# Moving the cache page loads of a hybrid decoder step from GpSimd's queue to SyncE's

## The chip, the cores and the metric

One Trainium2 chip, one core of it. The metric is the device time of one execution in microseconds (us), measured over several runs; the profile is of one further execution.

## What is computed

One inference step of a two-layer decoder trunk on 512 prompt tokens and 32 sample tokens (8 sequences of 4 new tokens, each with 512 cached keys in pages of 128). Each layer projects its input, feeds one half of the columns to a state-space mixer and the other half to sparse attention, joins both in an output projection, and ends with a dense (layer 0) or an expert (layer 1) feed-forward network. The parts that the change touches, cut to their core:

```python
def trunk_layer(x, ...):
    u, q, k, v, q_idx, k_idx, w_idx = split_columns(x @ w_in)
    ssm_out, ... = s5_mixer(u, ...)            # scan, GELU, then z = y @ w_glu (the gated linear unit)
    attn_out = attend(q, k, v, q_idx, w_idx, k_idx)
    mixed = concatenate([ssm_out, attn_out]) @ w_out
    x = layer_norm(ALPHA * x + mixed, ...)

def sample_attention(...):
    kidx_past = cache_kidx[page_table]         # 8 sequences x 4 pages
    idx = top_k(indexer_scores(q_idx, w_idx, kidx_past + new))
    # softmax(q . cache_k[page_table]) over the chosen keys, times cache_v[page_table]
```

The page table is an input, so the place of a page is known only when the kernel runs.

## The kernel before

Tokens stand as columns (544 of them, `T`), features on the 128 partitions. Each engine has an instruction list of its own, written out by hand, and they are ordered by semaphores alone. A DMA is issued by an engine's queue, and a wait in that queue holds up all that comes after it in the list.

**Weights.** SyncE (SP) issues nearly all weight tiles, in the order in which TensorE (PE) uses them, into `ring`, a ring of `RING` = 6 slots. `load(n, cols, src)` (its DMA is L347) fills the slot of tile n; from the sixth on it first waits until PE has begun tile n - 5 (`jobs_begun` at least n - RING + 2), by which the slot's last user is done. On PE a `job` waits for its tile (`w_loaded`) and multiplies it in `product` (its matmul is L569). A layer's tiles are: 15 of `w_in` (the last is `w_v`), 8 of `w_glu`, 8 of `w_out`, 8 of `w_ple`, and then the feed-forward blocks. The five tiles m = 0 to 4 of `w_glu` can be loaded while PE is still at the end of the input projection; tile m = 5 waits for the first `w_glu` job to begin.

**Pages.** GpSimd (POOL) issues the scattered transfers of the state-space mixer (L447, L459 to L461), the way back of its output (`y_in`, L463), and then the pages of the sample tokens. `load_pages` is a loop of 16 rounds (L466); a round reads a page number out of SBUF into a register (L467, `value_load`) and issues one DMA of 64 KB for each kind (L469). Sequences 0 to 3 are group r = 0, sequences 4 to 7 are r = 1. A layer calls it four times: index pages r = 0, key and value pages r = 0, index pages r = 1 (after `yd_ready`, since their place in `cat` is in use until then), key and value pages r = 1 (after the fourth `pv_ready`, since they lie in `PT`, the transposed probabilities of the prompt's attention, whose last use that signals). Between the last two calls it stores the new keys and values (L477 to L480).

**What PE does around it.** The prompt's attention goes over four blocks of 128 queries; in the last, the index scores of the sample tokens are made from the index pages (L746). After the last block PE waits for the same fourth `pv_ready`, and runs the eight `w_glu` jobs, while VectorE (DVE) searches the sample tokens' top 129 keys with MAX8 and MATCH_REPLACE8 (L1288, L1289) and puts the products of the gated unit (`glu`, L1518) in between, at rounds 9, 12 and 15 and after the end (L1522 makes the mask, `nosel_ready`). After the jobs PE waits until all its accumulators are empty, and makes the sample tokens' logits for r = 0 and then r = 1 (L788 to L793; each waits for its `pages_kv`, 32 DMAs). DVE and ACT make the softmax (L1526 to L1533), PE transposes it (L797, L798) and multiplies it with the value pages (L804, L805). When both groups are copied into `cat`, `w_out` begins (L569 again).

Of the kernel before, what the change touches and what calls it, by code (L numbers as in the profile page):

```python
# [18 lines left out]
NQT = SEQ // 128  # L19
# [3 lines left out]
NPOOL = NB * NPG + (NB * NPG + 3) // 4  # L23
# [8 lines left out]
RING = 6  # L32
# [19 lines left out]
def build(nc, io):  # L52
# [3 lines left out]
    with ctx:  # L56
        def sb(name, shape, dt=fp32):
            return ctx.enter_context(nc.sbuf_tensor(name, shape, dt))

        def sem(name):  # L60
            return ctx.enter_context(nc.semaphore(name))
# [15 lines left out]
        ptab = sb("ptab", [1, NB * NPG], i32)  # L77
# [71 lines left out]
        pgs = {0: (pgK, pgV, pgI)}  # L149
# [77 lines left out]
        consts_in, rel_in, ln_in = sem("consts_in"), sem("rel_in"), sem("ln_in")  # L227
# [13 lines left out]
        y_out, y_in, yd_ready, gelu_ready = sem("y_out"), sem("y_in"), sem("yd_ready"), sem("gelu_ready")  # L241
# [4 lines left out]
        pt_mm, pt_ready, pv_mm, pv_ready = sem("pt_mm"), sem("pt_ready"), sem("pv_mm"), sem("pv_ready")  # L246
        pages_kv = [sem("pages_kv0"), sem("pages_kv1")]
        pages_in = [sem("index_pages0"), sem("index_pages1")]
# [31 lines left out]
        def experts(l):  # L280
            return 2 if l == 0 else NE

        def first_block(l):
            return 0 if l == 0 else 2
# [52 lines left out]
        @block.sync  # L337
        def _(sp):
            for kc in range(KC):
                sp.dma_start(x[:, kc, :], io["x_t"][:, kc, :]).then_inc(x_in[kc], 16)  # L340
            sp.dma_start(lnp[:, :, :], io["ln_p"]).then_inc(ln_in, 16)

            def load(n, cols, src):

                if n >= RING:
                    sp.wait_ge(jobs_begun, n - RING + 2)
                sp.dma_start(ring[:, n % RING, 0:cols], src).then_inc(w_loaded[n % RING], 16)  # L347

            for l in range(L):
                n = JOBS[l]  # L350
                for m in range(WIN_T - 1):
                    load(n + m, 1024, io["w_in_t"][l, m])
                load(n + WIN_T - 1, KC * 136, io["w_v_t"][l])
                n += WIN_T
                for m in range(8):
                    load(n + m, 512, io["w_glu_t"][l, m])
                for m in range(8):
                    load(n + 8 + m, 1024, io["w_out_t"][l, m])
                for m in range(8):
                    load(n + 16 + m, 1280, io["w_ple_t"][l, m])  # L360
                n += 24
                def blocks(n, first, count):
                    with sp.Fori(0, count) as e:
                        blk = e + first
                        for k in range(BLOCK_JOBS):
                            sp.wait_ge(jobs_begun, e * BLOCK_JOBS + (n + k - RING + 2))
                            if k < 2 * FT:
                                src, cols = io["w_gu_t"][bass.ds(blk, 1), k, :, :], 1024
                            else:
                                src, cols = io["w_dn_t"][bass.ds(blk, 1), k - 2 * FT, :, :], SLOT  # L370
                            sp.dma_start(ring[:, (n + k) % RING, 0:cols],
                                         src.rearrange("o p c -> p (o c)")).then_inc(w_loaded[(n + k) % RING], 16)

                if l == 0:
                    blocks(n, first_block(l), experts(l))
                else:
                    sp.wait_ge(eid_ready, 1)
                    with sp.Fori(0, NE) as e:
                        blk = sp.value_load(eid[0:1, bass.ds(e, 1)], min_val=0, max_val=NE - 1) + first_block(l)
                        for k in range(BLOCK_JOBS):  # L380
                            sp.wait_ge(jobs_begun, e * BLOCK_JOBS + (n + k - RING + 2))
                            if k < 2 * FT:
                                src, cols = io["w_gu_t"][bass.ds(blk, 1), k, :, :], 1024
                            else:
                                src, cols = io["w_dn_t"][bass.ds(blk, 1), k - 2 * FT, :, :], SLOT
                            sp.dma_start(ring[:, (n + k) % RING, 0:cols],
                                         src.rearrange("o p c -> p (o c)")).then_inc(w_loaded[(n + k) % RING], 16)
                    sp.wait_ge(flag_ready, 1)
                    left = sp.value_load(flag[0:1, 0:1], min_val=0, max_val=2 * T)
                    with sp.If(left > 0):  # L390
                        blocks(n + BLOCK_JOBS * NE, first_block(l), NE)
            for kc in range(KC):
                sp.wait_ge(x_ready, KC * 2 * L + kc + 1)
                sp.dma_start(io["o_y"][:, kc, :], x[:, kc, :]).then_inc(y_stored, 16)
            sp.wait_ge(y_stored, 16 * KC)
# [3 lines left out]
        def _(pool):  # L399
# [16 lines left out]
            for l in range(L):  # L416
# [24 lines left out]
                for hf in range(2):  # L441
# [3 lines left out]
                    for s in range(CH):  # L445
                        r = CH - 1 - s
# [15 lines left out]
                pool.wait_ge(y_out, 16 * 12 * 2 * (l + 1))  # L462
                pool.dma_start(cat[:, 0:4, :], ydram.ap().rearrange("(k p) c -> p k c", p=128)).then_inc(y_in, 16)  # L463

                def load_pages(r, kinds, done):
                    with pool.Fori(0, 16) as i:  # L466
                        pg = pool.value_load(ptab[0:1, bass.ds(i + 16 * r, 1)], min_val=0, max_val=NPOOL - 1)  # L467
                        for dst, src in kinds:
                            pool.dma_start(dst[:, bass.ds(i, 1), :],  # L469
                                           src[l, bass.ds(pg, 1), :, :].rearrange("o p c -> p o c")).then_inc(done, 16)  # L470

                load_pages(0, ((pgs[0][2], io["c_i"]),), pages_in[0])
                load_pages(0, ((pgs[0][0], io["c_k"]), (pgs[0][1], io["c_v"])), pages_kv[0])
                pool.wait_ge(yd_ready, l + 1)
                load_pages(1, ((pgs[1][2], io["c_i"]),), pages_in[1])
                pool.wait_ge(tok_ready, 2 * l + 2)
                pool.dma_start(io["o_k"][l], kn[:, :]).then_inc(stored, 16)  # L477
                pool.dma_start(io["o_v"][l, :, 0:NQT, :], vtok[:, 0:NQT, :]).then_inc(stored, 16)
                pool.dma_start(io["o_v"][l, 0:NS, NQT, :], vtok[0:NS, NQT, :]).then_inc(stored, 16)
                pool.dma_start(io["o_ki"][l], kin[0:64, :]).then_inc(stored, 16)  # L480
                pool.wait_ge(pv_ready, NQT * (l + 1))
                load_pages(1, ((pgs[1][0], io["c_k"]), (pgs[1][1], io["c_v"])), pages_kv[1])

                pool.wait_ge(spv_ready, 2 * l + 2)
                pool.dma_start(pt[:, :, :], io["p_t"][l]).then_inc(pt_in, 16)
                if l == 0:
# [39 lines left out]
            for e in range(NE):  # L526
# [10 lines left out]
                dst, more = ys.ap()[BASE[e]:BASE[e] + CAPS[e], :], rows_of(e)[1]  # L537
# [1326 lines left out]
```

## Time and profile before

| | |
|---|---|
| median of 3 runs | 2388.24 us (2387.0 to 2398.16) |
| the profiled execution | 2391.08 us |
| its span on the core | 2389.4 us |
| PE matmul busy | 2054.8 us (86%), 11270 instructions |
| DVE busy | 699.0 us (29%) |
| ACT busy | 384.8 us (16%) |
| POOL busy | 239.3 us (10%) |

The span goes from the first to the last instruction that the profiler saw. Busy shares are averages over stages with quite different limits, so the stage around the change has to be read by itself. The chain of work is followed back from the last instruction; names such as POOLq are an engine's sequencer.

### The profile page before, as it was taken

The numbers are of one execution on the slowest core, as the hardware profiler recorded it, in microseconds if no ns is written. First come the engines' busy times: TensorE is split into PE (matmuls) and PEld (weight loads), VectorE is DVE, ScalarE is ACT, GpSimd is POOL, SyncE is SP. The second block draws the span as 40 slices with busy tenths as digits, with TensorE's granted clock in tenths as the row PEclk, the third lists the DMA queues.
The fourth block names the chain that finished last, engine by engine and source line by source line (L and its number), as shares of the span: only waits on it lengthen the run. The fifth ranks groups of instructions, "written<-read, shape, count | busy, mean of one in ns | idle before, by whom it ended". The sixth has DMA issues, their size and how long they took to land.

```text
span 2389.4 us, 29051 instructions
## 1 busy us (share of the span) xinstructions
PE 2054.8 (86%) x11270; PEld 1717.0 (72%) x11272; DVE 699.0 (29%) x1844; ACT 384.8 (16%) x821; POOL 239.3 (10%) x430
## 2 busy tenths in 40 slices
PE   7994546898999999998995555897999999999983
PEld 5774423677888888886874422686899999999982
DVE  2068786222100010002166777313300000000005
ACT  3121253102000000001212244103010011000012
POOL 0202341200000000000202240200100000000000
PEclk8996568699999999999996566787999999999995
DMA  3612211241122212221512210220446777778762
GB/s 123 185 32 30 55 60 31 94 146 51 62 71 83 76 58 76 81 70 35 115 40 27 49 53 21 93 80 12 155 155 221 248 270 253 259 272 277 273 248 82
DMA packets 77724, 275.94 MB, mean 115 GB/s; under 512 B 12948, under 2 KB 13684, under 8 KB 77408
## 3 DMA queue, kind: packets, MB, share of 16 engines
q1 hardware_dynamic: 56880, 216.40, 26.8%
q0 software_dynamic: 20720, 57.77, 9.1%
q8 instruction: 93, 1.52, 0.3%
q14 instruction: 31, 0.25, 0.0%
HBM read 246.57 MB, written 25.18 MB: 114 GB/s over the span
## 4 chain that ended last, share of the span: by engine, by line
PE 78%; DVE 11%; issue 4%; ACT 3%; DMA 2%; POOLq 1%; POOL 1%; DVEq 0%; ACTq 0%; SPq 0%
PE pair L569 42%; PE pair L937 22%; PE pair L591 3%; DVE phase L1289 3%; DVE phase L1288 2%; PE pair L804 1%; PE pair L721 1%; PE pair L731 1%; PE pair L672 1%; DVE phase L1259 1%; POOLq L467 1%; PE pair L821 1%; PE pair L929 1%; PE pair L718 1%; PE pair L890 1%
## 5 line engine op out<-in xcount | busy, mean ns | idle before, releaser
L569 PE MATMUL pair<-x_res,ring 128*128 128x272 f32 (+3 forms) x2944 | 689.7, 397 | 21.9 <-ACT x_res L1005 19.7
L569 PEld LDWEIGHTS pair<-x_res,ring 128*128 128x128 f32 (+1 forms) x2944 | 559.1, 190 | 149.1 <-issue 27.7
L937 PE MATMUL pair<-phase,ring 128*128 128x136 f32 (+5 forms) x4224 | 539.6, 290 | 9.7 <-issue 8.1
L937 PEld LDWEIGHTS pair<-phase,ring 128*128 128x128 f32 x4224 | 536.7, 191 | 11.8 <-issue 10.1
L569 PE MATMUL pair<-phase,ring 128*128 128x272 f32 x832 | 193.7, 393 | 2.4 <-DVE mark L1654 2.4
L569 PEld LDWEIGHTS pair<-phase,ring 128*128 128x128 f32 x832 | 157.9, 190 | 35.6 <-issue 3.2
L1680 DVE TENSOR_TENSOR phase<-sg,pair 128x136 f32<-128x136 f32 (+5 forms) x88 | 27.2, 309 | 363.6 <-ACT sg L1206 363.6
L569 PE MATMUL pair<-cat,ring 128*128 128x272 f32 x512 | 122.3, 403 | 1.8 <-ACT cat L1151 1.8
L569 PEld LDWEIGHTS pair<-cat,ring 128*128 128x128 f32 x512 | 100.1, 196 | 23.4 <-ACT cat L1151 2.1
L1651 DVE TENSOR_TENSOR phase<-sg,pair 128x544 f32<-128x544 f32 x22 | 15.9, 722 | 304.4 <-PE pair L569 304.4
L1206 ACT ACTIVATE sg<-pair 128x136 f32<-128x136 f32 (+5 forms) x88 | 25.9, 294 | 328.4 <-PE pair L937 328.4
L1288 DVE MAX8 phase<-phase 128x8 f32<-128x256 f32 (+3 forms) x128 | 76.4, 597 | 4.0
L1183 ACT ACTIVATE sg<-pair 128x544 f32<-128x544 f32 x22 | 13.7, 624 | 381.6 <-PE pair L569 381.6
L760 PE MATMUL pair<-cst,phase 128*128 128x128 f32 x160 | 31.6, 364 | 50.1 <-ACT phase L1108 49.1
L1289 DVE MATCH_REPLACE8 phase<-phase 128x256 f32<-128x256 f32 (+3 forms) x128 | 74.3, 581 | 0.0
L760 PEld LDWEIGHTS pair<-cst,phase 128*128 128x128 f32 x160 | 24.6, 187 | 60.7 <-ACT phase L1108 55.1
L421 POOL DMA_DIRECT2D phase<-ssm_t x2 | 1.1, 560 | 662.4 <-ACT x_res L1005 662.4
L1683 DVE COPY phase<-pair 128x272 f32<-128x272 f32 (+5 forms) x32 | 14.9, 467 | 170.5 <-PE pair L937 170.5
L718 PE MATMUL pair<-phase 128*128 128x128 bf16 (+3 forms) x62 | 19.2, 405 | 52.0 <-DVE phase L1451 47.6
L569 PE MATMUL pair<-acc,ring 128*128 128x272 f32 x256 | 59.1, 393 | 2.6 <-issue 2.6
L997 ACT ACTIVATE cat<-acc 128x544 f32<-128x544 f32 x32 | 20.3, 657 | 254.4 <-DVE acc L1256 254.4
L692 PE MATMUL pair<-phase 128*128 128x72 f32 x128 | 28.4, 423 | 35.7 <-DMA phase<-cat 35.7
(363 smaller groups left out, 1849.9 us busy)
## 6 DMA issues: line engine op xcount, KB each, us to landing
ring<-w_gu_t SPq DMA_DIRECT2D x220, 512.0 KB, 4.2
ring<-w_dn_t SPq DMA_DIRECT2D x80, 704.0 KB, 5.4
ring<-w_in_t SPq DMA_DIRECT2D x28, 512.0 KB, 4.2
ring<-w_ple_t SPq DMA_DIRECT2D x16, 640.0 KB, 3.9
ring<-w_out_t SPq DMA_DIRECT2D x16, 512.0 KB, 3.9
gathered_x<-phase POOLq DMA_DIRECT2D x9, 512.0 KB, 8.5
ring<-w_glu_t SPq DMA_DIRECT2D x16, 256.0 KB, 2.6
phase<-c_k POOLq DMA_DIRECT2D x64, 64.0 KB, 2.1
```

The source lines that it names most:

```text
L467: pg = pool.value_load(ptab[0:1, bass.ds(i + 16 * r, 1)], min_val=0, max_val=NPOOL - 1)
L569: last = mm(pair[s][0:rows, 512 * half:512 * half + b - a], w(kc), rhs(kc)[:, a:b], start=(i == 0), stop=(i == len(kcs) - 1))
L591: last = mm(o, ones[:, :], t(kc)[:, T // 2 * h:T // 2 * h + T // 2], start=(kc == tiles[0]), stop=(kc == tiles[-1]))
L672: last = mm(pair[2 + a][0:GC, 128 * e:128 * e + 128], Bb[k][lo:lo + 64, e], CP[k][lo:lo + 64, e, 0:CH].rearrange("p m c -> p (m c)"), star ...
L692: mm(y_at(e, a), toep[:, HP * a + e, :], U[:, HG * hf + 2 * e + a, 0:CW], start=(e % 6 == 0), stop=False, skip_group_check=True)
L718: mm(o[g], negid, hide, start=True, stop=False)
L760: last = nc.tensor.transpose(bank(6 + npt % 2)[:, 128 * i:128 * i + 128], Lg[:, 4 * g + i, 128 * kt:128 * kt + 128], ident)
L937: last = mm(pair[s][:, 512 * j:512 * j + CAPS[e]], w[:, 128 * kc:128 * kc + 128], src[:, kc, :], start=(kc == 0), stop=(kc == kn_ - 1))
L1206: A(sg[:, i % 2, 0:CAPS[e]], pair[s][:, 0:CAPS[e]], ACT.Silu).then_inc(silu_ready, 1)
L1288: link(V.max(eight, src))
L1289: link(V.match_replace(work[:, 0:n], eight, src, GONE))
L1680: V.tensor_tensor(hidg[e][:, i, :], sg[:, i % 2, 0:CAPS[e]], pair[s][:, 512:512 + CAPS[e]], ALU.mult).then_inc(emptied[s], 1)
```

## The change

The loop `load_pages` and its four calls leave GpSimd's list and stand in SyncE's, between `w_glu` tiles m = 4 and m = 5. The waits that stood before the calls go with them, with two that GpSimd had passed already (`consts_in`, for the page table, and `y_out`). The stores L477 to L480 keep their place in GpSimd's list, now straight after `y_in`.

```diff
--- before.py
+++ after.py
@@ -352,7 +352,25 @@
                     load(n + m, 1024, io["w_in_t"][l, m])
                 load(n + WIN_T - 1, KC * 136, io["w_v_t"][l])
                 n += WIN_T
-                for m in range(8):
+                for m in range(RING - 1):
+                    load(n + m, 512, io["w_glu_t"][l, m])
+
+                def load_pages(r, kinds, done):
+                    with sp.Fori(0, 16) as i:
+                        pg = sp.value_load(ptab[0:1, bass.ds(i + 16 * r, 1)], min_val=0, max_val=NPOOL - 1)
+                        for dst, src in kinds:
+                            sp.dma_start(dst[:, bass.ds(i, 1), :],
+                                         src[l, bass.ds(pg, 1), :, :].rearrange("o p c -> p o c")).then_inc(done, 16)
+
+                sp.wait_ge(consts_in, 80)
+                sp.wait_ge(y_out, 16 * 12 * 2 * (l + 1))
+                load_pages(0, ((pgs[0][2], io["c_i"]),), pages_in[0])
+                load_pages(0, ((pgs[0][0], io["c_k"]), (pgs[0][1], io["c_v"])), pages_kv[0])
+                sp.wait_ge(yd_ready, l + 1)
+                load_pages(1, ((pgs[1][2], io["c_i"]),), pages_in[1])
+                sp.wait_ge(pv_ready, NQT * (l + 1))
+                load_pages(1, ((pgs[1][0], io["c_k"]), (pgs[1][1], io["c_v"])), pages_kv[1])
+                for m in range(RING - 1, 8):
                     load(n + m, 512, io["w_glu_t"][l, m])
                 for m in range(8):
                     load(n + 8 + m, 1024, io["w_out_t"][l, m])
@@ -462,25 +480,11 @@
                 pool.wait_ge(y_out, 16 * 12 * 2 * (l + 1))
                 pool.dma_start(cat[:, 0:4, :], ydram.ap().rearrange("(k p) c -> p k c", p=128)).then_inc(y_in, 16)
 
-                def load_pages(r, kinds, done):
-                    with pool.Fori(0, 16) as i:
-                        ...
-                load_pages(0, ((pgs[0][2], io["c_i"]),), pages_in[0])
-                load_pages(0, ((pgs[0][0], io["c_k"]), (pgs[0][1], io["c_v"])), pages_kv[0])
-                pool.wait_ge(yd_ready, l + 1)
-                load_pages(1, ((pgs[1][2], io["c_i"]),), pages_in[1])
                 pool.wait_ge(tok_ready, 2 * l + 2)
                 ...
-                pool.wait_ge(pv_ready, NQT * (l + 1))
-                load_pages(1, ((pgs[1][0], io["c_k"]), (pgs[1][1], io["c_v"])), pages_kv[1])
-
                 pool.wait_ge(spv_ready, 2 * l + 2)
                 pool.dma_start(pt[:, :, :], io["p_t"][l]).then_inc(pt_in, 16)
```

## Rows read from the trace of the kernel before

**Rows 1.** The page's head, and its chain by engine (share of the span).
```profile
span 2389.4 us, 29051 instructions
PE 78%; DVE 11%; issue 4%; ACT 3%; DMA 2%; POOLq 1%; POOL 1%; DVEq 0%; ACTq 0%; SPq 0%
```

**Rows 2.** The chain in order of time, layer 0: start us, us, what.
```profile
404.84 0.06 POOLq L466
...
407.08 0.06 POOLq L466
...
407.86 0.51 issue
...
409.22 0.06 POOLq L466
...
439.48 2.06 DMA phase<-c_v
441.58 2.07 PE pair L788 x2
```

**Rows 3.** The same chain, layer 1.
```profile
1493.03 0.06 POOLq L466
...
1528.91 2.17 DMA phase<-c_v
```

**Rows 4.** Windows around the jobs: stretch, length, busy (count) per engine; clock, DMA, GB/s.
```profile
404.95:434.52 29.57, 29.57 (x128) 24.21 (x128) 18.98 (x39) 2.97 (x4) 14.13 (x26) 1.00 0.54 171
434.52:438.85 4.33, 2.64 (x15) 1.02 (x14) 0.72 (x1) 1.91 (x2) 2.14 (x4) 0.99 0.24 74
...
441.58:446.65 5.07, 5.06 (x14) 1.69 (x14) 0.00 (x0) 0.09 (x1) 0.00 (x0) 0.50 0.00 0
446.65:471.47 24.82, 21.49 (x90) 19.99 (x90) 2.90 (x8) 3.95 (x22) 0.00 (x0) 0.50 0.00 1
471.47:476.20 4.73, 4.73 (x11) 3.56 (x12) 0.00 (x0) 0.00 (x0) 4.19 (x8) 0.50 0.62 196
...
1493.15:1522.72 29.57, 29.57 (x128) 24.21 (x128) 18.29 (x37) 2.96 (x4) 13.88 (x26) 1.00 0.53 169
1522.72:1527.20 4.48, 2.76 (x15) 1.04 (x14) 0.72 (x1) 1.91 (x2) 2.17 (x5) 1.00 0.19 61
...
1531.13:1536.20 5.07, 5.06 (x14) 1.70 (x14) 0.00 (x0) 0.00 (x0) 0.00 (x0) 0.50 0.00 0
```

**Rows 5.** SyncE's issues in layer 0, 384 to 475 us, and the `w_glu` tiles' landing.
```profile
405.68 7.66 SPq L347 DMA_DIRECT2D ring<-w_glu_t  x3
416.68 56.42 SPq L347 DMA_DIRECT2D ring<-w_out_t  x6
...
DMA to landing us min/median/max: 2.6/2.8/2.8
```

**Rows 6.** Single lines, durations in ns: value_load on each queue, SyncE's DMA issues.
```profile
L467 POOLq TENSOR_LOAD <-ptab x128: 283/291/514, 271.3 to 1527.0; - x128
...
L379 SPq TENSOR_LOAD <-eid x8: 264/269/1386, 1692.4 to 2241.7; - x8
...
L386 SPq DMA_DIRECT2D ring<-w_gu_t x176: 332/333/352, 1701.2 to 2291.6; - x176
...
L347 SPq DMA_DIRECT2D ring<-w_in_t x2: 442/489/536, 6.4 to 6.9; - x2
```

**Rows 7.** VectorE in order of time, layer 0, end of the top-k search.
```profile
427.99 0.72 DVE L1518 TENSOR_TENSOR cat<-sg,pair 128x544 f32<-128x544 f32 x1 [2.06 <-ACT sg L1136]
...
431.05 0.43 DVE L1522 TENSOR_SCALAR phase<-phase 32x544 f32<-32x544 f32 x1
435.29 0.72 DVE L1518 TENSOR_TENSOR cat<-sg,pair 128x544 f32<-128x544 f32 x1 [3.81 <-ACT sg L1136]
```

**Rows 8.** GpSimd's last index page in layer 0; TensorE's wait at the index scores (384 to 475 us).
```profile
355.52 0.54 POOL L469 DMA_DIRECT2D cat<-c_i  x1 [0.99 <-issue]
...
PE pair L746 <- DVE phase L1477: 2.1, 1, 2.1
```

More of the change, by code:

```diff
@@ L463, in _ @@
                 pool.dma_start(cat[:, 0:4, :], ydram.ap().rearrange("(k p) c -> p k c", p=128)).then_inc(y_in, 16)
-                def load_pages(r, kinds, done):
-                    with pool.Fori(0, 16) as i:
[L467 to L470, printed above, removed]
-                load_pages(0, ((pgs[0][2], io["c_i"]),), pages_in[0])
-                load_pages(0, ((pgs[0][0], io["c_k"]), (pgs[0][1], io["c_v"])), pages_kv[0])
-                pool.wait_ge(yd_ready, l + 1)
-                load_pages(1, ((pgs[1][2], io["c_i"]),), pages_in[1])
                 pool.wait_ge(tok_ready, 2 * l + 2)
```

## The prediction

> **What bounds the kernel now.** I read the page first. The chain of work that ended last runs through TensorE for 78% of the span of 2389.4 us; GpSimd and its sequencer hold about 2% of it [rows 1]. That small share is the only place where the moved instructions touch the end of the kernel, so I went to it in the chain in order of time, once in each layer. In layer 0 the chain leaves TensorE at 404.84, goes round by round through GpSimd's page loop, ends with the landing of the last value page (issued at 439.48, 2.06 us) and comes back to TensorE at 441.58, at the sample logits for r = 1 [rows 2]. In layer 1 the same piece goes from 1493.03 to the page issued at 1528.91 [rows 3]. So the key and value pages of r = 1, which may only be loaded after the fourth `pv_ready`, are a bound today: the logits wait for them.
>
> The chain doesn't show what ran beside it. The windows do (their columns: engines PE, PEld, DVE, ACT, POOL). During the page loop TensorE did the eight `w_glu` jobs, 29.57 us at full clock from 404.95 to 434.52, so 3.70 us each; in layer 1 the same from 1493.15 to 1522.72 [rows 4]. Then come a gap, the logits of r = 0, a gap, and the logits of r = 1. In layer 1 the stretch of 4.48 us after the jobs holds 2.76 us of matmuls, so r = 0 takes 2.76 us after a gap of 1.72 [rows 4]. It ends at 1527.20, and r = 1 starts at 1531.13: there the pages cost 3.93 us. In layer 0, r = 0 ends at 434.52 + 4.48 = 439.00, and r = 1 starts at 441.58: 2.58 us. This is all that quicker pages could give back directly, 6.5 us in both layers. The reader is to see that two things come almost together here, the end of the jobs and the end of the page loads, and that a change which delays either one by more than a few us delays the kernel.
>
> **What the change removes.** GpSimd loses four loops in each layer. Only the last of them is on the chain. The stores behind the first three are issued earlier, and nothing in this layer waits for them; next the queue waits for `spv_ready`, which comes after the logits, so its `p_t` load just moves with them. I cost GpSimd's side at nothing. For the first three loops the cover is long: in layer 0 the last index page was issued at 355.52, and the stage that first reads the second group of index pages lies past 384 us, where TensorE waited for VectorE and not for a DMA [rows 8]. With that cover gone, each us of a late index page would cost a us; SyncE, which starts at the same signals, would have to be some 20 us slower than GpSimd. The five `w_glu` tiles ahead of the loops in SyncE's list go out as before.
>
> **What it adds to SyncE.** Before, SyncE issued the last three `w_glu` tiles at the pace of the jobs: m = 5 at 405.68, just after the first job began, m = 7 some 7 us later, and `w_out` from 416.68 on [rows 5]. Now m = 5 stands behind the whole last loop, 16 page numbers and 32 DMAs that start at the same `pv_ready`, 404.84. Behind m = 5 are queued m = 6, m = 7, all of `w_out` and the rest of the weights. TensorE waits for m = 5 after five jobs, at 404.95 + 5 x 3.70 = 423.4 in layer 0, and at 1511.6 in layer 1.
>
> The question is then how long SyncE takes for the loop. GpSimd's round starts at 407.08 and the next at 409.22, 2.14 us. Of this two DMA issues are about 0.51 each [rows 2]; 1.12 are reading the number and running the loop. Reading it costs SyncE the same: 269 ns median against GpSimd's 291 [rows 6]. Its DMA issue with an address from a register takes 333 ns, when the queue has been quiet. In the only burst of the trace, at the kernel's start, issues took 442 to 536 ns [rows 6]. No row shows SyncE issuing two register-addressed DMAs at once, so I bound a round: 1.12 + 2 x 0.333 = 1.79 from below, 1.12 + 2 x 0.536 = 2.19 from above, which is also about GpSimd's own round. I take 1.12 + 0.333 + 0.43 = 1.88, since a pair follows a pause of over 1 us, so the first should be a quiet one and the second near the low end of the burst. The loop is 16 x 1.88 = 30.1 us, between 28.6 and 35.0.
>
> **The sum, for each layer.** Tile m = 5 is issued at 404.84 + 30.1 = 434.9, lands 2.8 us later (median of these tiles in that stretch [rows 5]) at 437.7, and TensorE has stood still for 437.7 - 423.4 = 14.3 us. Layer 1: 1493.03 + 30.1 + 2.8 = 1525.9, against 1511.6, again 14.3. The next two tiles follow within about 1 us and land during job 5. `w_out` comes at about 437 instead of 416.68, and its first job begins long after; that stays hidden by the logits, the softmax and the value matmuls, some 34 us. Without that cover each us late would cost a us.
>
> After such a stop the matmuls restart at half clock. The row for that: `w_out` begins at 471.47 after a thin stretch at 0.50 and stays at 0.50 for 4.73 us [rows 4]. Half of that is lost, 2.36 us. So the jobs end 14.3 + 2.4 = 16.7 us late.
>
> The pages have landed by then (the last issued near 435), so the waits of 2.58 and 3.93 us go. Does r = 1 also get faster? It runs today at clock 0.50 in 5.07 us, twice the 2.76 of r = 0. Without the wait it would start 4.48 us after the jobs. The clock was down by 4.33 us after their end in layer 0 (full in the stretch to 438.85), and in layer 1 it was still full 4.48 us after [rows 4]. So r = 1 begins about where it falls. I leave it at 5.07 and keep 2.76 as the bound: 2.3 us a layer. The 24.82 us after it, softmax to last copy, ran at 0.50 all through although TensorE was busy for 21.49 of them [rows 4], so that work doesn't bring the clock up, and I leave it as it is.
>
> VectorE's search is interrupted by the late product too: the one at round 15 ended at 428.71, and the mask was made by 431.48, 2.8 us later, while the last product came at 435.29 [rows 7]. That pair of jobs is 7.3 us behind the one before, so the mask remains hidden under it; this adds nothing.
>
> Layer 0: 16.7 - 2.58 = 14.1 us. Layer 1: 16.7 - 3.93 = 12.8 us. Sum 26.9 us on the profiled execution's 2391.08 (2389.4 of span and 1.7 around it), 2418. That execution is 2.84 above the median of 2388.24, so for a median I say 2415.
>
> **A rule beside it.** The trace has the issue of 32 pages take 34.6 us (404.84 to 439.48), and one page lands about 2 us after its issue [rows 2]. The Trainium skill, DMA: Bandwidth & Descriptors, section Issuing engines are not separate DMA queues, says that issuing from another engine saves only the sequencer's issue time, usually small beside the transfer. By that rule the move would do nothing but free an issue time that hardly counts, and no tile would be late; that is the second rival below. The trace doesn't agree: here the issue is the long part.
>
> **The rivals.** (1) The other side: SyncE issues so fast that m = 5 is not late. It must land by 423.4, so the loop must end by 420.6: 15.8 us, 0.99 a round. Then the pages no longer hold the logits, and both waits go, 6.5 us: 2382. With the restart's cost, break-even is a stop of about 0.9 us, a round of 1.04. For it speaks that SyncE's issue is shorter than GpSimd's. Against it: the read of the number and two issues alone are 0.27 + 2 x 0.333 = 0.94, with no loop and no address arithmetic, which fill most of the 1.12. The skill's rule above is this case. 4 in 100.
> (2) The late tile comes as I say, but the clock, fresh from three jobs, holds through softmax and value matmuls. These 21.5 us would halve, 10.7 a layer, and r = 1 would take 2.76: 26.9 - 21.5 - 4.6 = 0.8 us, about 2389. Against it: in both layers r = 1 ran at 0.50 after jobs at 1.00, so a long stretch at full clock does not carry that far. 5 in 100.
> (3) The loop on SyncE is slower than GpSimd's, because back-to-back issues stall: at 2.6 a round, 41.6 us, the stop is 25.8 and the sum 26.9 + 23 = 50, so 2438. For it speak only the long issues of the start, when 512 KB tiles queued up; a page is 64 KB. 5 in 100.
> (4) The move does nothing to the time, as something else hides the late tile. I find no cover: the chain has TensorE directly behind the jobs. 2 in 100.
>
> **How the numbers follow.** My forecast has 84 in 100 and gives 2415. Its own range: a round from 1.79 to 2.19 is -3 to +10 in both layers, r = 1 at full clock -4.6, part of the softmax at full clock some -4 more: 2403 to 2426. For 8 in 10 in all I take 2400 to 2428. The limit of what counts as a change, 0.5%, is 12 us, about the spread of the three runs: slower means over 2400. Slower: the forecast nearly whole and (3), 0.87. Within: (2), (4) and the forecast's lowest edge, 0.08. Faster: (1), 0.05.
>
> **What the profile after would show.** TensorE waiting about 14 us in each layer in front of the sixth `w_glu` job, released by the DMA of that tile, and SyncE's issue of it near 435 and 1523. The window right after that wait at clock 0.50 for some 4 us. No wait for a value page at the logits of r = 1. SyncE's rounds at 1.8 to 2.2 us. The prediction is wrong if a round takes about 1 us, if r = 1 and the value matmuls run at full clock, or if the difference lies anywhere but between `pv_ready` and the first `w_out` job.

## The result: 1.6% slower, 2.4 us above the range

The changed kernel takes 2430.38 us (median of 4 runs, 2425.32 to 2432.74) where the kernel before takes 2390.51 (4 runs). The ratio is 1.0163, 95% interval 1.0146 to 1.0180. The forecast was 2415 with a range up to 2428: slower, as forecast, but by half as much again. Of the 2.4 us above the range, 2.3 come from the kernel before, whose median had been 2388.24 when the forecast was made; the move itself, 39.9 us, is the range's upper end of 39.8 and not its middle. The profiled execution took 2428.20 us with a span of 2426.4, that is 37.1 more than the one of before.

The page of the changed kernel: its span, the chain by engine, and the costliest matmul line of the `w_glu` jobs (busy us, mean ns, then the idle time before it and who ended it). L573 is what L569 was before.

```profile
span 2426.4 us, 29052 instructions
...
PE 78%; DVE 11%; ACT 3%; issue 3%; SPq 2%; DMA 2%; POOL 0%; DVEq 0%; ACTq 0%; POOLq 0%
...
L573 PE MATMUL pair<-acc,ring 128*128 128x272 f32 x256 | 63.6, 411 | 41.7 <-DMA ring<-w_glu_t 39.1
```

GpSimd and its queue, 1% each in [rows 1], are down to 0% of the chain, and SyncE's queue has come in with 2%. The last line says why: TensorE now stands still for 39.1 us in all in front of `w_glu` jobs, for a tile.

The same windows as [rows 4], cut where the changed kernel has its steps (columns as there):

```profile
405.68:424.25 18.57, 18.57 (x80) 15.09 (x80) 12.30 (x24) 2.34 (x3) 0.00 (x0) 1.00 0.18 53
424.25:445.27 21.02, 0.00 (x1) 0.03 (x1) 2.30 (x6) 0.00 (x0) 0.00 (x0) 0.59 0.27 79
445.27:458.16 12.89, 12.89 (x48) 10.10 (x48) 3.34 (x7) 0.62 (x1) 0.00 (x0) 0.87 0.67 224
458.16:462.74 4.58, 2.89 (x15) 1.21 (x15) 0.72 (x1) 1.91 (x2) 0.00 (x0) 0.95 0.00 0
462.74:467.81 5.07, 5.06 (x15) 1.70 (x14) 1.66 (x4) 0.84 (x2) 0.00 (x0) 0.50 0.00 0
467.81:492.63 24.82, 21.48 (x90) 19.98 (x91) 2.90 (x8) 3.96 (x22) 0.00 (x0) 0.50 0.00 1
...
1535.22:1553.33 18.11, 0.01 (x1) 0.03 (x1) 2.30 (x6) 0.00 (x0) 0.00 (x0) 0.56 0.30 88
1553.33:1566.85 13.52, 13.52 (x48) 10.50 (x48) 3.34 (x7) 0.62 (x1) 0.00 (x0) 0.83 0.65 214
1566.85:1571.23 4.38, 2.69 (x15) 1.04 (x14) 0.72 (x1) 1.91 (x2) 0.00 (x0) 1.00 0.00 0
1571.23:1575.97 4.74, 4.73 (x15) 1.49 (x14) 1.66 (x4) 0.84 (x2) 0.00 (x0) 0.54 0.00 0
```

Five jobs (18.57 us in both layers), then a stop of 21.02 us in layer 0 and 18.11 in layer 1 in which TensorE does nothing, then three jobs that take 12.89 and 13.52 us where three jobs at full clock take 11.09 (29.57 x 3 / 8). The logits for r = 0 and r = 1 now follow one another without a wait. After them, softmax and value matmuls take the same 24.82 us at the same granted clock of 0.50 as in [rows 4]; in layer 1 (1575.97 to 1600.79) they do too.

The timeline of TensorE names the releaser (start us, us, what, in brackets the idle time before it):

```profile
445.27 12.89 PE L573 MATMUL pair<-acc,ring 128*128 128x272 f32 x48 [21.02 <-DMA ring<-w_glu_t]
...
1553.33 13.52 PE L573 MATMUL pair<-acc,ring 128*128 128x272 f32 x48 [18.11 <-DMA ring<-w_glu_t]
```

And the timeline of SyncE's queue shows what stood ahead of the tile:

```profile
406.44 0.34 SPq L362 DMA_DIRECT2D phase<-c_k  x1
...
409.10 0.35 SPq L362 DMA_DIRECT2D phase<-c_k  x1
...
441.06 0.35 SPq L362 DMA_DIRECT2D phase<-c_k  x1
...
442.29 1.30 SPq L347 DMA_DIRECT2D ring<-w_glu_t  x3
...
1517.46 0.35 SPq L362 DMA_DIRECT2D phase<-c_k  x1
...
1549.38 0.35 SPq L362 DMA_DIRECT2D phase<-c_k  x1
...
1550.50 1.29 SPq L347 DMA_DIRECT2D ring<-w_glu_t  x3
```

Before, these three tiles went out from 405.68 on, at the pace of the jobs [rows 5]. Now tile m = 5 goes out at 442.29, after 16 rounds. From the first page of the first round to the first page of the last, 15 rounds take 34.62 us, 2.31 each; in layer 1 they take 31.92, 2.13 each.

**Where the 37 us lie.** From the first `w_glu` job to the first `w_out` job, layer 0 took 471.47 - 404.95 = 66.52 us before and takes 492.63 - 405.68 = 86.95 now: +20.4. Layer 1 took 67.87 (to 1561.02) and takes 84.14 (to 1600.79): +16.3. Together 36.7 of 37.0 us of span. The rest, +0.7 ahead of it in layer 0, +2.3 between the two stages and -2.8 behind them, nearly cancels. The first three loops, moved as well, run in the first two of these stretches; e1 below moves them alone and finds no cost. I give the rest no cause.

### The profile page after: what moved, and what is told of

Read it like the earlier page. It is cut to its first block, busy times and chain, and to the rows that moved or that the text cites. A ratio compares the mean times of both kernels' runs of the same rounds, so it can differ in the third digit from the quotient of the medians.

```text
span 2426.4 us, 29052 instructions
## 1 busy us (share of the span) xinstructions
PE 2061.5 (85%) x11272; PEld 1721.0 (71%) x11272; DVE 699.2 (29%) x1844; ACT 385.6 (16%) x821; POOL 136.6 (6%) x237
## 4 chain that ended last, share of the span: by engine, by line
PE 78%; DVE 11%; ACT 3%; issue 3%; SPq 2%; DMA 2%; POOL 0%; DVEq 0%; ACTq 0%; POOLq 0%
PE pair L573 42%; PE pair L941 22%; PE pair L595 3%; DVE phase L1293 2%; DVE phase L1292 2%; PE pair L808 1%; SPq L362 1%; PE pair L725 1%; PE pair L735 1%; PE pair L676 1%; DVE phase L1263 1%; PE pair L722 1%; PE pair L825 1%; PE pair L933 1%; SPq L360 1%
## 5 line engine op out<-in xcount | busy, mean ns | idle before, releaser
L573 PE MATMUL pair<-x_res,ring 128*128 128x272 f32 (+3 forms) x2944 | 690.3, 397 | 22.0 <-ACT x_res L1009 19.7
L573 PEld LDWEIGHTS pair<-x_res,ring 128*128 128x128 f32 (+1 forms) x2944 | 559.6, 190 | 149.2 <-issue 27.7
L573 PE MATMUL pair<-phase,ring 128*128 128x272 f32 x832 | 193.8, 393 | 2.4 <-DVE mark L1658 2.4
L573 PEld LDWEIGHTS pair<-phase,ring 128*128 128x128 f32 x832 | 157.9, 190 | 35.6 <-issue 3.2
L573 PE MATMUL pair<-cat,ring 128*128 128x272 f32 x512 | 122.1, 403 | 1.8 <-ACT cat L1155 1.8
L573 PEld LDWEIGHTS pair<-cat,ring 128*128 128x128 f32 x512 | 100.0, 196 | 23.4 <-ACT cat L1155 2.1
L1655 DVE TENSOR_TENSOR phase<-sg,pair 128x544 f32<-128x544 f32 x22 | 15.9, 720 | 304.5 <-PE pair L573 304.5
L573 PE MATMUL pair<-acc,ring 128*128 128x272 f32 x256 | 63.6, 411 | 41.7 <-DMA ring<-w_glu_t 39.1
L573 PEld LDWEIGHTS pair<-acc,ring 128*128 128x128 f32 x256 | 50.9, 200 | 55.3 <-issue 44.2
L1187 ACT ACTIVATE sg<-pair 128x544 f32<-128x544 f32 x22 | 13.7, 624 | 381.6 <-PE pair L573 381.6
```

Source lines behind the costliest of these rows:

```text
L573: last = mm(pair[s][0:rows, 512 * half:512 * half + b - a], w(kc), rhs(kc)[:, a:b], start=(i == 0), stop=(i == len(kcs) - 1))
```

## The experiments

The theory: TensorE waits for a tile that is queued behind SyncE's page loop, so the cost is the length of that loop less the five jobs that cover it, plus a restart, less the page waits that go. The rivals: the first three loops cost something too; the pages contend with the tiles as transfers; GpSimd's list, changed as well, is what is late. A second question came with the numbers: why a round takes 2.31 and 2.13 us and not 1.88.

One measure serves for all kernels: the time from the first `w_glu` job to the logits for r = 1, in the profiled execution (before: 36.63 and 37.98 us). A round is the time from the start of one key page's DMA to the next, as a mean over the loop.

| kernel | round, layer 0 / 1 | stop for a tile | first job to r = 1 | sum against before | measured difference of medians |
|---|---|---|---|---|---|
| changed kernel | 2.31 / 2.13 | 21.0 / 18.1 | 57.06 / 54.58 | +37.0 | +39.9 |
| e1_last_on_pool | - | none | 36.72 / 37.63 | -0.3 | +0.4 |
| e2_only_last_on_sp | 2.05 / 2.13 | 17.0 / 18.0 | 53.72 / 54.50 | +33.6 | +31.0 |
| e3_tiles_by_act | 2.38 / 2.14 | none | 38.74 / 35.27 | -0.6 | -1.5 |
| e8_tiles_first | - | none | 45.51 / 43.62 | +14.5 | +13.7 |
| e4_pad | 2.25 / 2.12 | 19.9 / 18.0 | 56.84 / 54.57 | +36.8 | +34.4 (one run) |
| e9_shift2 | 2.23 / 2.11 | 20.1 / 17.8 | 59.14 / 54.47 | +39.0 | +39.9 (one run) |
| e9_shift5 | 2.04 / 2.12 | 17.1 / 18.0 | 53.74 / 54.50 | +33.6 | +29.5 (one run) |
| e9_shift9 | 2.04 / 2.34 | 16.7 / 21.9 | 53.58 / 58.05 | +37.0 | +31.6 (one run) |
| e10_half | - | 3.1 / 1.7 | 38.98 / 37.24 | +1.6 | -1.5 |
| e5_numbers_ahead | 1.01 / 1.04 a pair | 0.7 / 1.1 | 35.81 / 35.76 | -3.0 | -2.7 |
| e7_pool_ahead | 1.19 / 1.20 a pair | none | 34.94 / 33.95 | -5.7 | -5.5 |
| e6_interleaved | 1.10 / 1.14 a pair, tiles included | none | 33.95 / 34.00 | -6.7 | -7.6 |

The runs of the kernel before beside them lay between 2387 and 2399, so a single run can be off by several us. The last two columns agree within 3.1 us where several runs stand behind the median, and within 5.4 us for the single runs.

**e1_last_on_pool**: the first three loops stay on SyncE, the last goes back.

```diff
-                sp.wait_ge(pv_ready, NQT * (l + 1))
-                load_pages(1, ((pgs[1][0], io["c_k"]), (pgs[1][1], io["c_v"])), pages_kv[1])
...
+                pool.wait_ge(pv_ready, NQT * (l + 1))
+                pool_pages(1, ((pgs[1][0], io["c_k"]), (pgs[1][1], io["c_v"])), pages_kv[1])
                 pool.wait_ge(spv_ready, 2 * l + 2)
```

> The first three page loops stay on SyncE, the last one (key and value pages of r = 1, behind pv_ready) goes back to GpSimd. Late-tile theory (all of the loss is the w_glu tile that stands behind the last loop): the time of the kernel before, 0 +- 6 us. Rival (having page loops on SyncE costs something wherever they stand, or GpSimd's earlier stores do): three of the four loops are still moved, so a good part of the +37 us stays, above +10 us.

Measured 2390.88, ratio 0.9999 (0.9988 to 1.0010). Three of the four loops cost nothing on SyncE: tile m = 5 behind them goes out 0.73 us after the first job (404.77 against 404.04), as before. The waits for the value pages are back, at 2.68 us in layer 0 and 3.60 in layer 1 (the timeline of TensorE in layer 0, where L799 is the first matmul of the logits):

```profile
440.76 2.07 PE L799 MATMUL pair<-phase,cst 32*128 32x512 f32 x2 [2.68 <-DMA phase<-c_v]
```

**e2_only_last_on_sp**: the other half, made from the kernel before. Only the fourth loop moves.

```diff
-                for m in range(8):
+                for m in range(RING - 1):
+                    load(n + m, 512, io["w_glu_t"][l, m])
...
+                sp.wait_ge(pv_ready, NQT * (l + 1))
+                load_pages(1, ((pgs[1][0], io["c_k"]), (pgs[1][1], io["c_v"])), pages_kv[1])
+                for m in range(RING - 1, 8):
                     load(n + m, 512, io["w_glu_t"][l, m])
```

> Only the last page loop goes to SyncE, the first three stay on GpSimd. Late-tile theory: the whole loss, +37 +- 5 us over the kernel before, with TensorE waiting 18 to 21 us per layer for the sixth w_glu tile. Rival (the loss is spread over the loops): under +20 us. Beside that, the round of the last loop in layer 0: 2.28 us again if something in that stretch slows SyncE; nearer 2.0 if it is the loop's place in the instruction list.

Measured 2421.53, ratio 1.0125 (1.0104 to 1.0147). The timeline of TensorE in layer 0 (L579 is the job's matmul there):

```profile
440.71 13.74 PE L579 MATMUL pair<-acc,ring 128*128 128x272 f32 x48 [17.03 <-DMA ring<-w_glu_t]
```

This one loop brings the stops by itself, 18.02 us in layer 1. It brings 31 us, not 40. In layer 0 its round took 2.05 us instead of 2.31, with the same instructions in the loop; by the sums of the table that is 3.4 of the 9 us, and the rest, outside this stage, has no cause that a run shows. The shorter round opened the second question.

**e3_tiles_by_act**: all loops stay on SyncE, but the three tiles behind the last one are issued by ScalarE's queue, between its own steps of the gated unit.

```diff
-                for m in range(RING - 1, 8):
-                    load(n + m, 512, io["w_glu_t"][l, m])
...
+                        if m < 6:
+                            t = JOBS[l] + WIN_T + RING - 1 + m // 2
+                            act.wait_ge(jobs_begun, t - RING + 2)
+                            act.dma_start(ring[:, t % RING, 0:512], io["w_glu_t"][l, RING - 1 + m // 2]).then_inc(w_loaded[t % RING], 16)
```

> All page loops on SyncE as in the changed kernel, but w_glu tiles 5 to 7 are issued by ACT's queue, at the pace of the jobs. Late-tile theory: no wait for a tile, the jobs end about 29.6 us after they begin; the page loop of 36.5 us in layer 0 and 34 us in layer 1 now holds the logits of r = 1, about as GpSimd's 36.7 and 38.1 us did: the time of the kernel before, 0 +- 6 us. Rival (the loop on SyncE costs by itself, through the DMA engines or the waits): most of the +37 us stays.

Measured 2389.06, ratio 0.9990 (0.9980 to 1.0000). The timeline of TensorE:

```profile
404.70 29.57 PE L571 MATMUL pair<-acc,ring 128*128 128x272 f32 x128 [1.33 <-issue]
...
443.44 2.07 PE L790 MATMUL pair<-phase,cst 32*128 32x512 f32 x2 [4.65 <-DMA phase<-c_v]
```

Eight jobs in one piece, at full speed, while SyncE issues the same 32 pages: the stop is the tile's place in the queue, and neither contention between the transfers nor anything on GpSimd. The run also shows that SyncE's loop was no gain for the pages: the logits for r = 1 still waited for them, 4.65 us in layer 0 (1.24 in layer 1).

**e8_tiles_first**: on SyncE, the three tiles ahead of the loop instead of behind it.

```diff
-                sp.wait_ge(pv_ready, NQT * (l + 1))
-                load_pages(1, ((pgs[1][0], io["c_k"]), (pgs[1][1], io["c_v"])), pages_kv[1])
                 for m in range(RING - 1, 8):
                     load(n + m, 512, io["w_glu_t"][l, m])
+                sp.wait_ge(pv_ready, NQT * (l + 1))
+                load_pages(1, ((pgs[1][0], io["c_k"]), (pgs[1][1], io["c_v"])), pages_kv[1])
```

> On SyncE the three w_glu tiles 5 to 7 come ahead of the last page loop. The loop can begin only when job 3 has begun, about 8 us after pv_ready. Late-tile theory with the page loop as the second bound: no wait for a tile, but the pages land at about 8 + 36.5 + 2 us after pv_ready in layer 0 and 8 + 34 + 2 in layer 1, so the logits of r = 1 wait 10 us and 6 us longer than before: +16 +- 6 us. If only the tile counted and the pages did not: 0. If the order on SyncE did not matter: +37.

Measured 2404.18, ratio 1.0047 (1.0030 to 1.0063). The jobs run through, and the wait moves to the pages, since the loop now starts only when the third job has begun (layer 0; 9.59 us in layer 1):

```profile
450.70 2.07 PE L792 MATMUL pair<-phase,cst 32*128 32x512 f32 x2 [10.53 <-DMA phase<-c_v]
```

Whichever stands behind on this one queue is late. The loop is simply too long for it.

**e10_half**: the dose. Eight rounds on SyncE, the other eight on GpSimd, with a semaphore of their own.

```diff
+                with sp.Fori(0, 8) as i:
+                    pg = sp.value_load(ptab[0:1, bass.ds(i + 16, 1)], min_val=0, max_val=NPOOL - 1)
...
+                with pool.Fori(0, 8) as i:
+                    pg = pool.value_load(ptab[0:1, bass.ds(i + 24, 1)], min_val=0, max_val=NPOOL - 1)
```

> Half the dose: eight rounds of the last loop on SyncE ahead of the w_glu tiles, eight on GpSimd at the same time. Late-tile theory: 8 rounds of 2.1 to 2.3 us are 17 to 18.4 us, the sixth tile lands 2 to 3 us late instead of 18 to 21, a short stop that may or may not cost the clock (0 to 2.4); both waits for pages (2.6 and 3.9 us) go. In all 0 +- 5 us against the kernel before. If the loss did not hang on the length of the loop but on the mere order on SyncE: +15 us or more.

Measured 2388.80, ratio 0.9989 (0.9976 to 1.0003). The timeline of TensorE (L584 is the job):

```profile
427.36 12.93 PE L584 MATMUL pair<-acc,ring 128*128 128x272 f32 x48 [3.09 <-DMA ring<-w_glu_t]
...
1516.47 11.24 PE L584 MATMUL pair<-acc,ring 128*128 128x272 f32 x48 [1.73 <-DMA ring<-w_glu_t]
```

Half the rounds leave stops of 3.09 and 1.73 us, instead of 21.0 and 18.1: eight rounds fewer of 2.1 to 2.3 us each. After the stop of 3.09 three jobs took 12.93 us, after 1.73 they took 11.24, nearly full speed.

**e4_pad** and **e9_shift2, e9_shift5, e9_shift9**: the same loop, further down in SyncE's list. e4 puts in five waits that have long been satisfied (three instructions a layer in its trace). e9 puts in 2, 5 or 9 reads of a number that nobody uses, ahead of the wait for `pv_ready`, so that they are done long before the loop begins.

```diff
+                for _ in range(5):
+                    sp.wait_ge(consts_in, 80)
                 load_pages(1, ((pgs[1][0], io["c_k"]), (pgs[1][1], io["c_v"])), pages_kv[1])
```

```diff
+                for i in range(2):
+                    sp.value_load(ptab[0:1, i:i + 1], min_val=0, max_val=NPOOL - 1)
                 sp.wait_ge(pv_ready, NQT * (l + 1))
```

> The changed kernel with five waits that are already met in front of the last page loop in each layer, which shifts that loop and all that follows in SyncE's instruction list. In the changed kernel the rounds of the four loops with two DMAs took 2.02 (layer 0, r = 0), 2.28 (layer 0, r = 1), 2.03 (layer 1, r = 0) and 2.13 us (layer 1, r = 1). If the place in the list sets the extra time, the round of the last loop in layer 0 changes by over 0.05 us, and so do loops behind it. If the stretch does (what else runs then), it stays at 2.28 and 2.13.

> The changed kernel with two more reads of page numbers, unused, ahead of the wait for pv_ready, where SyncE stands idle: they cost nothing in time and shift the last loop in SyncE's instruction list. If the loop's place in the list sets its extra time in layer 0: a round other than the 2.28 to 2.31 us of the changed kernel, anywhere between 2.0 and 2.4, while layer 1's may move too. If the stretch in which it runs sets it: 2.28 in layer 0 and 2.13 in layer 1, within 0.03.

> As the shift by two, with five unused reads. Place theory: a round in layer 0 that differs from that of the changed kernel or of the other shifts by over 0.05 us. Stretch theory: 2.28 and 2.13 within 0.03.

> As the shift by two, with nine unused reads. Place theory: a round in layer 0 that differs from that of the changed kernel or of the other shifts by over 0.05 us. Stretch theory: 2.28 and 2.13 within 0.03.

One run each: 2424.02, 2430.16, 2419.74 and 2421.85. The times of single runs decide nothing, the rounds do. SyncE's queue in layer 1, first with 5 reads, then with 9:

```profile
1517.56 0.34 SPq L362 DMA_DIRECT2D phase<-c_k  x1
...
1519.67 0.35 SPq L362 DMA_DIRECT2D phase<-c_k  x1
```

```profile
1521.40 0.36 SPq L362 DMA_DIRECT2D phase<-c_k  x1
...
1523.73 0.36 SPq L362 DMA_DIRECT2D phase<-c_k  x1
```

2.11 against 2.33 us from one round to the next, in the same stretch of the same work; and TensorE's stop there grew from 18.01 to 21.92. In layer 0 the two kernels have 2.04, where the changed kernel has 2.31. Each kernel has one trace, but e3 and e10_half, whose loop in layer 0 stands where the changed kernel's does, repeat its rounds: 2.66 or 2.65 us for the first and 2.26 to 2.30 for the others, except for a single one of 3.29 in e3. So a slow round belongs to no layer and no transfer: it moves with the number of instructions ahead of the loop.

The chain inside a round shows which pieces grow. From the second DMA of a round to the next read of a number, in the changed kernel (start us, us, what; L359 is the loop, L360 the read, L362 the DMA):

```profile
409.67 0.34 SPq L362
410.01 0.14 issue
410.16 0.03 SPq L359
410.19 0.06 issue
410.25 0.04 SPq L359
410.30 0.19 issue
410.49 0.06 SPq L359
410.55 0.05 issue
410.60 0.28 SPq L360
```

and the same in e9_shift5:

```profile
410.38 0.34 SPq L362
410.72 0.05 issue
410.77 0.04 SPq L359
410.81 0.04 issue
410.85 0.04 SPq L359
410.89 0.12 issue
411.02 0.06 SPq L359
411.07 0.04 issue
411.12 0.28 SPq L360
```

0.93 us against 0.74, and the DMA and the read are as long in both. What grows are the pauses in front of the loop's own few instructions, and they make 0.19 of the 0.27 us between these two kernels' rounds. That the place sets the round is shown by these runs; what in the place costs is not. The Trainium skill, Runtime: NRT & Kernel Launch, section Instruction fetch mechanics, says that a taken branch to an instruction outside the two pages at hand has to wait until the target's page has been fetched by DMA. In the 35 us of the changed kernel's loop in layer 0 the view of the DMA queues has one packet of instructions for 16 rounds:

```profile
q14 instruction: 1, 0.01, 0.1%
```

so there is no such fetch in every round, and the cause stays open.

**e5_numbers_ahead**: the 16 numbers are read before the wait for `pv_ready`, and the loop is unrolled, so that only DMAs follow the wait.

```diff
+                nums = [sp.value_load(ptab[0:1, 16 + i:17 + i], min_val=0, max_val=NPOOL - 1) for i in range(16)]
                 sp.wait_ge(pv_ready, NQT * (l + 1))
-                load_pages(1, ((pgs[1][0], io["c_k"]), (pgs[1][1], io["c_v"])), pages_kv[1])
+                for i, pg in enumerate(nums):
+                    for dst, src in ((pgs[1][0], io["c_k"]), (pgs[1][1], io["c_v"])):
+                        sp.dma_start(dst[:, i:i + 1, :],
+                                     src[l, bass.ds(pg, 1), :, :].rearrange("o p c -> p o c")).then_inc(pages_kv[1], 16)
```

> The changed kernel, but SyncE reads the 16 page numbers of the last loop into registers ahead of the wait for pv_ready, and issues the 32 DMAs straight after it without a loop. If reading the number and running the loop are the long part (1.2 to 1.4 us of a round): 32 issues at 0.55 us are 17.6 us, the sixth tile lands 1 to 2 us late, the waits for pages go: -3 +- 4 us against the kernel before. If the issues slow down when nothing stands between them (rival): at 1 us each the tile is 16 us late, +20 us or more.

Measured 2386.94, ratio 0.9995 (0.9986 to 1.0004): no difference from the kernel before that is clear of the noise. SyncE's queue:

```profile
405.59 0.35 SPq L375 DMA_DIRECT2D phase<-c_k  x1
...
406.60 0.34 SPq L375 DMA_DIRECT2D phase<-c_k  x1
...
420.51 1.37 SPq L347 DMA_DIRECT2D ring<-w_glu_t  x3
```

A pair takes 1.01 us, the tile is issued 15.9 us after the first job (404.59) instead of 36.6, and TensorE's stops shrink to 0.71 and 1.08 us. More than half of the loop was reading numbers and looping; the 32 pages alone, in the same place, cost next to nothing.

**e6_interleaved**: the same, with tiles m = 5, 6, 7 after the third, eighth and thirteenth pair. **e7_pool_ahead**: the kernel before, with the numbers read ahead on GpSimd's queue.

```diff
+                for i, pg in enumerate(nums):
+                    if i % 5 == 3:
+                        load(n + 5 + i // 5, 512, io["w_glu_t"][l, 5 + i // 5])
```

```diff
+                nums = [pool.value_load(ptab[0:1, 16 + i:17 + i], min_val=0, max_val=NPOOL - 1) for i in range(16)]
                 pool.wait_ge(pv_ready, NQT * (l + 1))
```

> As numbers ahead on SyncE, with w_glu tiles 5, 6 and 7 put between the page issues (behind the third, eighth and thirteenth pair). Late-tile theory: no tile is late and no page is late, so the two waits of 2.6 and 3.9 us of the kernel before go: -6.5 +- 3 us against before (-0.27%). Rival (the logits of r = 1 then lose as much by the clock): 0.

> The kernel before, with GpSimd reading the 16 page numbers ahead of the wait and issuing the 32 DMAs of the last loop without a loop. At 0.62 us an issue the loop of 34.6 us becomes 20 us, the pages land 14 us earlier, and the logits of r = 1 no longer wait: -6.5 +- 3 us against before, as with the interleaved order on SyncE. If the queue itself is what matters: less than on SyncE by 3 us or more.

e6: 2382.03, ratio 0.9970 (0.9959 to 0.9981). e7: 2384.16, ratio 0.9971 (0.9961 to 0.9981). Both beat both kernels. In e6 the jobs run through, and r = 1 follows r = 0 directly in both layers:

```profile
408.73 29.57 PE L577 MATMUL pair<-acc,ring 128*128 128x272 f32 x128 [1.29 <-issue]
439.99 1.09 PE L796 MATMUL pair<-phase,cst 32*128 32x512 f32 x2 [1.69 <-DVE cat L1526]
...
442.68 1.91 PE L796 MATMUL pair<-phase,cst 32*128 32x512 f32 x2
```

Their gains, 7.6 and 5.5 us, are about the 6.5 us that the prediction put on the two page waits. Which queue issues the pages matters little once the reads are out of the way: the intervals of the two kernels overlap almost wholly.

## Why the prediction was right in kind and too low in size

- **What bounds the stage, and what the last loop would hold up:** right. TensorE stops before the sixth job in both layers, released by the tile's DMA; e2 shows the one loop to be enough, e1 and e3 show that nothing else in the change costs.
- **GpSimd's side and the first three loops at nothing:** right (e1: 0.9999).
- **The page waits that go:** right. From the end of the jobs to r = 1 it took 7.06 and 8.41 us before [rows 2 to 4] and takes 4.58 and 4.38 now, 2.5 and 4.0 less, where 2.58 and 3.93 were forecast.
- **The restart, 2.4 us:** right. The three jobs lost 1.80 and 2.43 us.
- **The landing, 2.8 us:** right, 2.98 and 2.83 from the issue to the first job.
- **r = 1 at 5.07 and the tail as before:** right within 0.3 us (5.07 and 4.74; 24.82 in both). `w_out` stayed hidden: its first job starts 0.91 us after the last value product, released by ScalarE, as before.
- **The failed step: the round of SyncE's loop, "1.12 + 0.333 + 0.43 = 1.88", 30.1 us for 16.** It was 2.31 and 2.13 us, and the tile was issued 36.6 us after the first job in layer 0 and 33.9 in layer 1 (442.29 - 405.68; 1550.50 - 1516.65), where 30.0 was forecast. The 0.333 + 0.43 for the two DMAs was not too low: each is 0.34 to 0.35, 0.69 together. Too low was the 1.12, which was GpSimd's remainder (what is left of a round without its two DMAs) carried over with the words that reading the number "costs SyncE the same". The read does; the rest of the round does not. Taking two DMAs of 0.69 from the rounds, SyncE's remainder is 1.35 at its best (2.04) and 1.44 and 1.62 in the changed kernel. Some of it lies between the two DMAs of the changed kernel, 0.55 to 0.57 us from start to start for an instruction of 0.34; part is the pauses at the loop that depend on the place.

The size comes out of this one term. Stops of 21.02 and 18.11 instead of 14.3 each are 10.5 us more; 26.9 + 10.5 = 37.4, against 37.1 measured between the two profiled executions. The medians lie 39.9 apart; the four runs of the one spread over 7.4 us and those of the other over 11.2.

The upper bound was too low for the same reason: 2.19 let only the DMAs grow, and the remainder was held at GpSimd's one value; layer 1's 2.13 falls inside it, layer 0's 2.31 does not. The trace of the kernel before had a row for part of SyncE's remainder. SyncE runs a loop of its own there, over the experts (L378), which reads one number a round (L379) and ends with a DMA (L386). Its queue's timeline and the view of L379:

```profile
1814.75 0.33 SPq L386 DMA_DIRECT2D ring<-w_dn_t  x1
```

```profile
L379 SPq TENSOR_LOAD <-eid x1: 293/293/293, 1815.6 to 1815.6; - x1
```

From the last DMA of a round to the next read that is about 0.85 us, where the same piece takes 0.93 in the changed kernel and 0.74 in e9_shift5. With the changed kernel's 0.80 from the read to the first page (410.60 to 411.40) and 0.57 to the second, a round comes to about 2.2 us; this is an estimate, made afterwards.

Of the rivals, (1) put its break-even at a round of 1.04 us, and e5 bears it out: with 1.01 and 1.04 a pair it left stops of about 1 us and came out level with the kernel before. Rival (2), the clock that holds through softmax and value matmuls, did not occur: they took 24.82 us at 0.50. Nor did rival (3), stalls of DMAs issued together: no DMA in the changed kernel's last loops took over 0.36 us (in e3 a single one took 1.35). The Trainium skill, DMA: Bandwidth & Descriptors, section Issuing engines are not separate DMA queues, says that the issue time saved by another engine is usually small beside the transfer. In the changed kernel one DMA's 0.35 us is indeed small beside the 1.8 us to its landing, but the 32 pages took 35.5 us to issue (406.44 to 441.97), reads and loop included, so for the loop as a whole the trace differs from it. The prediction calls this rule's case the second rival; it is worked out there as rival (1).

## What to carry to other kernels

Before a loop of DMAs moves to another queue, work out how long it takes there and when the first thing queued behind it is due. Take a round from a loop on that same queue, whole or piece by piece, and leave the bound open where there is none: here the part between the DMAs was larger than the DMAs. What needs no signal, such as reading page numbers into registers, goes ahead of the wait, and a tile that gates TensorE goes in between the pages: on SyncE this turned +1.6% into -0.3%, and on GpSimd the reads ahead of the wait were enough for -0.3%.

## What was not expected of the hardware

The same loop with the same operands ran at 2.04 to 2.34 us a round (2.38 with e3's one long round), depending on where it stood in SyncE's list; up to 4.8 us over 16 rounds, on the path. And the price of a restart was not the same after every stop of TensorE: after 0.71, 1.08 and 1.73 us the next three jobs took 11.24 us, after 3.09 us 12.93, after 17 to 22 us 12.89 to 14.27, against 11.09 at full clock. The logits of r = 0 behind them differ too: after 0.71, 1.08 and 1.73 us they took 3.51, 3.18 and 3.92 us, at a granted clock of 0.73, 0.80 and 0.65, and after 3.09 us 2.69 at 1.00. e7 has 3.68 at 0.69 in layer 0 without any stop, so that the short stop is the cause is not shown.
